# A fused decoder trunk on eight cores: each group's norm for the next stage emitted right after that group's last residual update

## The chip, the cores and the metric

One Trainium2 chip, all eight cores. Every core runs the same program on its own share: one prompt sequence of 2048 tokens and 16 of the 128 decode sequences (64 tokens). There is no communication between cores. The metric is the device time of the slowest core in microseconds, median of the runs.

## What is computed

Two layers of a decoder trunk with D = 1024, FFN width 2816, all of it preceded by RMSNorms:

```python
def rmsnorm(x, g):
    y = x * rsqrt(mean(x * x) + EPS)
    return y * g

def trunk_layer(x, p, ...):
    x = x + 0.5 * swiglu(rmsnorm(x, g_ffn1), w_ffn1_up, w_ffn1_down)
    z = rmsnorm(x, g_mix) @ w_in          # 6144 wide
    ...                                   # three mixers: spatial gate, short conv, pooling
    x = x + merged @ w_o
    x = x + 0.5 * swiglu(rmsnorm(x, g_ffn2), w_ffn2_up, w_ffn2_down)
    x = x + sigmoid(rmsnorm(x, g_ple) @ w_ple_gate) * (p @ w_ple_proj)
    return x
# after both layers: rmsnorm(x, g_final)
```

## The kernel before

**Tiles and groups.** The core's tokens are done in two tiles of 1024 prompt tokens; tile 1 also carries the 64 decode tokens. The residual stream lies transposed in SBUF, `xT` as 128 partitions by 8 chunks d of the model width by tokens, fp32; the normalised input of a stage is `hT`, bf16, in the same layout. The tokens of a tile are split into groups: two of 512 in tile 0; three of 384, 384 and 320 in tile 1. (Some steps of the mixer use 512, 512 and 64 there.)

**Stages.** A layer is the first FFN, the mixer, the second FFN and PLE (the gated input embedding). Every stage ends with a projection whose output chunk d = 0..7 is added to `xT`: in the FFN 22 matmuls per chunk and group (down, line 505 on), in the mixer 8 (`w_o`, line 902 on), in PLE 8 for the gate and 2 for the projection of p. In the FFN and the mixer chunk d is done for all groups before chunk d+1. PLE goes by pairs of chunks: group 0's d = 6 and 7, then group 1's, and so on. At the end of the second layer comes `store_y`: final norm in place, transposes by TensorE (line 954), copies to a staging buffer by ScalarE and VectorE, and stores.

**Statistics of the norm.** After each residual update `post_x_update` has ScalarE square the new chunk into a scratch (line 419), and queues a matmul with a matrix of 1/1024 (line 424) that adds the chunk's sum of squares to a PSUM bank kept for the group. The queue holds up to 8 such statistics matmuls back, so that TensorE does not wait for the square. `flush_stats()` at the end of a stage emits what is left.

**The norm itself** (`rmsnorm`, fused form). ScalarE takes a logarithm of the bank (line 452) and an exponential of minus half of it (line 455), into one `ms` and one `rstd` buffer that all groups share. For the first group a tiny logarithm (line 451) comes first, so that the load of the activation table runs early. VectorE then applies `rstd` and the gain in 8 instructions (line 462) that count as one step: whoever reads `hT` of that group waits for the eighth. Every stage begins with the norms of all groups in turn, then `warm(n)`: 50 (FFN, store), 70 (mixer) or 60 (PLE) matmuls of 128 columns on TensorE that compute nothing needed. The first FFN of a tile uses an unfused form of the norm.

**Order.** The program is a list of steps, each with an engine, reads and writes. A scheduler class turns reads and writes into semaphore waits; it never reorders. Each engine runs its steps in the order in which they were added. Steps of the same engine that write or read the same buffer also wait.

**Next stage's head.** The FFN begins with two slabs (two chunks of the hidden width) for group 0, then for group 1, and so on; 16 matmuls each (line 378), then SiLU on ScalarE (line 483) and a multiply on VectorE (line 485). The mixer begins with the u projection, 32 matmuls per group, and in tile 1 with transposes of loaded state ahead of it (line 587). PLE's items are gate matmuls, sigmoid (line 561), multiply (line 565), add to `xT` (line 567) and the square. PSUM has 8 banks: one per group for statistics, the other six or five in rotation. Weights come in slabs through four slots; POOL issues the load of a slot when its last reader is done. SP issues loads of x and p and all stores. During the first FFN's down projection one block of p is loaded and transposed after each chunk (line 534).

Of the kernel before, what the change touches and what calls it, by code (L numbers as in the profile page):

```python
# [13 lines left out]
L = 2  # L14
# [130 lines left out]
def build_nc():  # L145
# [34 lines left out]
    with ExitStack() as es:  # L180
# [226 lines left out]
        stat_bank = {}  # L407
        pending_stats = []

        def post_x_update(d, g, scratch):  # L410
            c0, n, _, gid = g[:4]
            cs = slice(c0, c0 + n)
            gi = [q[:2] for q in groups_now].index(g[:2])
            sb_i = stat_bank[gi]
            if scratch == "h":
                sq_ap, sq_res = hT[:, d, cs], ("h", gid, d)
            else:
                sq_ap, sq_res = R[:, d, cs], ("R", d, gid)
            S.add("act", lambda e, sq_ap=sq_ap, d=d, cs=cs: e.activation(out=sq_ap, in_=xT[:, d, cs], func=AF.Square),  # L419
                  reads=[("x", d, gid)], writes=[sq_res], name="fsq")  # L420

            def do_stat(sq_ap=sq_ap, sq_res=sq_res, sb_i=sb_i, n=n, d=d):
                def emit(e):
                    return e.matmul(banks[sb_i][:, :n], ones_bf[:], sq_ap, start=(d == 0), stop=(d == 7))  # L424
                S.add("pe", emit, reads=[sq_res, "ones_bf"], writes=[("bank", sb_i)], name="fstat")
            pending_stats.append(do_stat)
            if len(pending_stats) > 8:
                pending_stats.pop(0)()
# [41 lines left out]
        def ffn(l, which, groups, interleave=(), fused_in=False):  # L470
            gbase = G_FFN1 if which == 0 else G_FFN2
            interleave = list(interleave)
            for g in groups:
                rmsnorm(g, lambda c: vcol(l, gbase, c), fused=fused_in)
            warm(WARM_FFN)
            def up_item(f, g, wg, wu, sres):
                c0, n, _, gid = g[:4]
                cs = slice(c0, c0 + n)
                bg, bu = nb(), nb()
                pe_mm(bg, banks[bg][:, :n], [(wg[:, kk, :], hT[:, kk, cs]) for kk in range(8)], [sres, ("h", gid)], "up_g")  # L480
                pe_mm(bu, banks[bu][:, :n], [(wu[:, kk, :], hT[:, kk, cs]) for kk in range(8)], [sres, ("h", gid)], "up_u")
                ti = rotate("tmpA", 2)
                S.add("act", lambda e, ti=ti, bg=bg, n=n: e.activation(out=tmpA[ti][:, :n], in_=banks[bg][:, :n], func=AF.Silu),  # L483
                      reads=[("bank", bg)], writes=[("tmpA", ti)], name="silu")
                S.add("dve", lambda e, ti=ti, bu=bu, n=n, f=f, cs=cs: e.tensor_tensor(out=R[:, f, cs], in0=tmpA[ti][:, :n], in1=banks[bu][:, :n], op=ALU.mult),  # L485
                      reads=[("tmpA", ti), ("bank", bu)], writes=[("R", f, gid)], name="act")
            HEAD = 2
            head = [consume() for _ in range(HEAD)]
            for g in groups:
                for f in range(HEAD):  # L490
                    k, (wg, wu), sres = head[f]
                    up_item(f, g, wg, wu, sres)
            for f in range(HEAD):
                release(head[f][0])
            for f in range(HEAD, NF):
                k, (wg, wu), sres = consume()
                for g in groups:
                    up_item(f, g, wg, wu, sres)
                release(k)
            for d in range(8):  # L500
                k, (wd,), sres = consume()
                for g in groups:
                    c0, n, _, gid = g[:4]
                    cs = slice(c0, c0 + n)
                    b = nb()
                    pe_mm(b, banks[b][:, :n], [(wd[:, kk, :], R[:, kk, cs]) for kk in range(NF)],
                          [sres] + [("R", kk, gid) for kk in range(NF)], "down")
                    S.add("dve", lambda e, b=b, n=n, d=d, cs=cs: e.scalar_tensor_tensor(out=xT[:, d, cs], in0=banks[b][:, :n], scalar=0.5, in1=xT[:, d, cs],  # L508
                                                                                      op0=ALU.mult, op1=ALU.add),
                          reads=[("bank", b), ("x", d, gid)], writes=[("x", d, gid)], name="res")  # L510
                    post_x_update(d, g, "h")
                release(k)
                if interleave:
                    interleave.pop(0)()
            while interleave:
                interleave.pop(0)()
            flush_stats()
# [24 lines left out]
            return [("pT", t0) for t0 in range(c0, c0 + n, 128)] if n >= 128 else [("pT", c0)]  # L542

        def ple(l, tile, groups):
            for g in groups:
                rmsnorm(g, lambda c: vcol(l, G_PLE, c), fused=True)
            warm(WARM_PLE)
            for s4 in range(4):
                if s4 % 2 == 0:
# [2 lines left out]
                for g in groups:  # L552
                    for dd in range(2):
# [13 lines left out]
                        S.add("dve", lambda e, tb_=tb_, n=n, d=d, cs=cs: e.tensor_tensor(out=xT[:, d, cs], in0=xT[:, d, cs], in1=tmpB[tb_][:, :n], op=ALU.add),  # L567
                              reads=[("tmpB", tb_), ("x", d, gid)], writes=[("x", d, gid)], name="padd")
                        post_x_update(d, g, "R")
                release(k)  # L570
                if s4 % 2 == 1:
                    release(kp)
# [28 lines left out]
        def mixer(l, tile, groups, mgroups):  # L601
            pgroups = [g for g in groups if g[2] == "p"]
            sgroups = [g for g in groups if g[2] == "s"]
            for g in mgroups:
                rmsnorm(g, lambda c: vcol(l, G_MIX, c), fused=True)
            warm(WARM_MIX)
            if KDEBUG and tile == 1 and l == 0:
                S.add("sp", lambda e: e.dma_start(out=dbg_h, in_=hT[:, :, 1024:1088]), reads=[("h", groups[2][3])], dma_sem="dbg2", name="dbgh")
# [286 lines left out]
            for s4 in range(4):  # L895
                k, (wo,), sres = consume()
                for dd in range(2):
                    d = 2 * s4 + dd
                    for g in mgroups:
# [5 lines left out]
                        S.add("dve", lambda e, b=b, n=n, d=d, cs=cs: e.tensor_tensor(out=xT[:, d, cs], in0=xT[:, d, cs], in1=banks[b][:, :n], op=ALU.add),  # L905
                              reads=[("bank", b), ("x", d, gid)], writes=[("x", d, gid)], name="wores")
                        post_x_update(d, g, "h")
                release(k)
            flush_stats()

# [25 lines left out]

        def store_y(tile, groups):
            OFF = L * NV
            for g in groups:
                rmsnorm(g, lambda c: vec_sb[:, OFF + c:OFF + c + 1], final=True, fused=True)  # L940
            warm(WARM_FFN)
            blocks = [(yp[tile * 1024 + i * 128: tile * 1024 + (i + 1) * 128, :], i * 128, 128, i // 4) for i in range(8)]
            if tile == 1:
# [23 lines left out]
        for tile in range(2):  # L967
# [12 lines left out]
            def dumpx(i, groups=groups, tile=tile):  # L980
                if KDEBUG and tile == 0:
                    S.add("sp", lambda e: e.dma_start(out=dbg_xs[i], in_=xT[:, :, 0:64]), reads=xres(groups[0]), dma_sem=f"dx{i}", name="dumpx")
            for l in range(L):
                ffn(l, 0, mgroups, interleave=load_p(l, tile, groups), fused_in=(l > 0))
                dumpx(4 * l + 0)
                mixer(l, tile, groups, mgroups)
                dumpx(4 * l + 1)
                ffn(l, 1, mgroups, fused_in=True)
                dumpx(4 * l + 2)
                ple(l, tile, mgroups)  # L990
                dumpx(4 * l + 3)
            store_y(tile, mgroups)
        assert slab_state["next_use"] == len(slabs), (slab_state, len(slabs))

        S.finalize()
# [93 lines left out]
```

How the kernel before makes its waits and increments, by code:

```python
        def run(ename, e):  # L115
            waited = {}
            for op in per[ename]:
                need = {}
                for d in op.deps:
                    dop = ops[d]
                    if dop.dma_sem is not None:
                        key = ("dma", dop.dma_sem)
                    elif dop.eng == ename and ename not in SELF_SYNC:
                        continue
                    else:
                        key = ("eng", dop.eng)
                    if need.get(key, 0) < dop.count:
                        need[key] = dop.count
                for key, c in need.items():
                    if waited.get(key, 0) >= c:
                        continue
                    waited[key] = c
                    e.wait_ge(dma_sems[key[1]] if key[0] == "dma" else sems[key[1]], c)
                ins = op.emit(e)
                if op.dma_sem is not None:
                    lst = ins if isinstance(ins, (list, tuple)) else [ins]
                    assert len(lst) == op.ndma, (op.name, len(lst), op.ndma)
                    for i_ in lst:
                        i_.then_inc(dma_sems[op.dma_sem], 16)
                elif op.signals:
                    ins.then_inc(sems[ename], 1)
# [872 lines left out]
            @block.sync  # L1014
            def _(e):
                run("sp", e)
                for n_, c_ in S.dma_counts.items():
                    e.wait_ge(dsems[n_], c_)
```

## Time and profile before

| | |
|---|---|
| median of 3 runs | 3601.36 us (3599.07 to 3601.42) |
| profiled execution | 3602.24 us |
| its span, slowest core (core 1) | 3600.5 us (other cores 3589.5 to 3599.3) |
| TensorE busy | 3309.5 us, 92% |
| VectorE busy | 1266.1 us, 35% |
| ScalarE busy | 882.3 us, 25% |
| GpSimd busy | 706.4 us, 20% |
| mean granted TensorE clock | 0.966 to 0.969 |
| DMA | 250.63 MB, 70 GB/s |

Busy time is a sum over the span; the time of the kernel is set by what TensorE does and by what it waits for at the ends of stages. In the rows below, PE is TensorE, PEld its weight loads, DVE VectorE, ACT ScalarE. A granted clock of 1 is 2.4 GHz, 0.5 is 1.2 GHz.

### The profile page before, as it was taken

To read this page: it belongs to the slowest core of one execution; us is meant where nothing else is said; L and a number is where in the kernel's file an instruction comes from. 1 tells how busy PE (TensorE), PEld (TensorE's weight loads), DVE (VectorE), ACT (ScalarE), POOL (GpSimd) and SP (SyncE) were. 2 spreads that over 40 slices of the span, in tenths; PEclk is the share of its full clock that TensorE was granted. 3 is DMA by queue.
4 is the path that set the end of the run, shared out by engine and by line. 5 is a ranking of instruction groups with operands and counts; after the bars stand their busy time and mean duration, and the time that the engine had idled before them with its cause. 6 is when DMAs were issued, how large, how long until landed. Compare 5 with 4: busy or idle time off the path is not lost.

```text
span 3600.5 us, 53066 instructions; the slowest of 8 cores (3589.5 to 3600.5 us)
## 1 busy us (share of the span) xinstructions
PE 3309.5 (92%) x19381; PEld 1842.3 (51%) x19381; DVE 1266.1 (35%) x2158; ACT 882.3 (25%) x1687; POOL 706.4 (20%) x785
## 2 busy tenths in 40 slices
PE   4999899998999899998699979999989997999996
PEld 3445344443445344444566635666646663566653
DVE  2112844114212744114421275432252127543225
ACT  2113222113113322113311332221131133232113
POOL 1221321211221421211021141122012114111200
PEclk9999899999999899999999999999999999999999
DMA  5885575884795665884378564668547856556842
GB/s 105 75 87 64 63 76 59 76 79 50 71 87 64 65 71 60 77 84 50 105 76 82 70 67 49 69 62 79 55 47 71 85 65 66 54 62 64 80 50 62
DMA packets 797724, 250.63 MB, mean 70 GB/s; under 512 B 702078, under 2 KB 791550, under 8 KB 797440
## 3 DMA queue, kind: packets, MB, share of 16 engines
q0 software_dynamic: 783888, 220.51, 61.3%
q1 hardware_dynamic: 13584, 26.74, 2.4%
q8 instruction: 162, 2.65, 0.3%
q14 instruction: 90, 0.74, 0.1%
HBM read 458.28 MB, written 10.10 MB: 130 GB/s over the span
## 4 chain that ended last, share of the span: by engine, by line
PE 80%; DVE 10%; issue 3%; ACT 3%; DMA 2%; SPq 1%; DVEq 0%; ACTq 0%
PE bank L378 77%; DVE sb_hT L462 3%; DVE sb_lev L767 2%; PE bank L388 2%; DVE sb_xT L567 1%; DVE sb_tmpB L565 1%; DMA sb_stage<-xp 1%; ACT sb_tmpA L561 1%; PE bank L424 1%; DVE sb_xT L462 1%; DMA yp<-sb_stage 1%; ACT sb_rstd L455 0%; ACT sb_hT L443 0%; DVE sb_tmpB L711 0%; DVE sb_tmpB L853 0%
## 5 line engine op out<-in xcount | busy, mean ns | idle before, releaser
L378 PE MATMUL bank<-sb_hT,sb_slot 128*128 128x512 bf16 (+3 forms) x11200 | 2096.4, 346 | 88.5 <-DVE sb_hT L462 53.2
L378 PEld LDWEIGHTS bank<-sb_hT,sb_slot 128*128 128x128 bf16 x11200 | 1081.4, 99 | 1049.4 <-issue 162.5
L378 PE MATMUL bank<-sb_R,sb_slot 128*128 128x512 bf16 (+2 forms) x5120 | 978.6, 342 | 0.2
L378 PEld LDWEIGHTS bank<-sb_R,sb_slot 128*128 128x128 bf16 x5120 | 501.4, 98 | 410.9 <-issue 3.9
L485 DVE TENSOR_TENSOR sb_R<-sb_tmpA,bank 128x512 bf16<-128x512 f32 (+2 forms) x440 | 261.1, 594 | 963.6 <-PE bank L378 962.2
L357 POOL DMA_DIRECT2D sb_slot<-w_ffn_up x352 | 308.0, 881 | 1166.7 <-PE bank L378 1103.1
L483 ACT ACTIVATE sb_tmpA<-bank 128x512 f32<-128x512 f32 (+2 forms) x440 | 229.7, 523 | 996.0 <-PE bank L378 988.9
L419 ACT ACTIVATE sb_hT<-sb_xT 128x512 bf16<-128x512 f32 (+2 forms) x240 | 133.2, 555 | 654.0 <-DVE sb_xT L508 570.4
L357 POOL DMA_DIRECT2D sb_slot<-w_in x168 | 148.1, 897 | 729.8 <-PE bank L378 531.2
L508 DVE SCALAR_TENSOR_TENSOR sb_xT<-bank,sb_xT 128x320 f32<-128x320 f32 (+1 forms) x160 | 95.6, 598 | 553.5 <-PE bank L378 553.5
L877 ACT ACTIVATE sb_tmpA<-bank 128x512 f32<-128x512 f32 (+2 forms) x240 | 125.4, 523 | 378.8 <-PE bank L378 308.7
L462 DVE SCALAR_TENSOR_TENSOR sb_hT<-sb_xT,sb_vec_sb,sb_rstd 128x512 bf16<-128x512 f32 (+2 forms) x320 | 185.7, 652 | 88.5 <-ACT sb_rstd L455 87.1
L357 POOL DMA_DIRECT2D sb_slot<-w_ffn_down x64 | 85.9, 1342 | 459.2 <-PE bank L378 283.6
L885 DVE TENSOR_TENSOR sb_tmpA<-sb_tmpA,bank 128x512 f32<-128x512 f32 (+2 forms) x160 | 95.1, 594 | 185.3 <-PE bank L378 185.3
L400 PE MATMUL bank<-sb_ones_bf 128*128 128x128 bf16 x1425 | 96.1, 232 | 5.7 <-POOL sb_hist_c L259 3.5
L400 PEld LDWEIGHTS bank<-sb_ones_bf 128*128 128x128 bf16 x1425 | 92.1, 105 | 9.2 <-issue 7.2
L565 DVE TENSOR_TENSOR sb_tmpB<-sb_tmpA,bank 128x512 f32<-128x512 f32 (+2 forms) x80 | 47.5, 594 | 88.2 <-ACT sb_tmpA L561 70.2
L419 ACT ACTIVATE sb_R<-sb_xT 128x512 bf16<-128x512 f32 (+2 forms) x80 | 44.4, 555 | 124.1 <-DVE sb_xT L567 124.1
L905 DVE TENSOR_TENSOR sb_xT<-sb_xT,bank 128x512 f32<-128x512 f32 (+2 forms) x80 | 47.5, 594 | 71.5 <-PE bank L378 71.4
L882 DVE TENSOR_TENSOR sb_tmpB<-sb_tmpA,bank 128x512 f32<-128x512 f32 (+2 forms) x80 | 47.5, 594 | 68.6 <-PE bank L378 64.0
L926 PE MATMUL bank<-sb_ident,sb_stage 128*128 128x128 f32 (+1 forms) x136 | 19.7, 292 | 55.3 <-DMA sb_stage<-xp 54.5
L424 PE MATMUL bank<-sb_hT,sb_ones_bf 128*128 128x512 bf16 (+2 forms) x240 | 68.1, 342 | 0.2
(134 smaller groups left out, 1429.4 us busy)
## 6 DMA issues: line engine op xcount, KB each, us to landing
sb_slot<-w_ffn_up POOLq DMA_DIRECT2D x352, 256.0 KB, 5.5
sb_slot<-w_ffn_down POOLq DMA_DIRECT2D x64, 704.0 KB, 8.1
sb_slot<-w_in POOLq DMA_DIRECT2D x144, 256.0 KB, 6.3
sb_slot<-w_in POOLq DMA_DIRECT2D x24, 512.0 KB, 5.7
sb_stage<-xp SPq DMA_DIRECT2D x16, 512.0 KB, 4.2
sb_slot<-w_o POOLq DMA_DIRECT2D x16, 512.0 KB, 7.8
sb_slot<-w_ple_gate POOLq DMA_DIRECT2D x16, 512.0 KB, 5.9
yp<-sb_stage SPq DMA_DIRECT2D x16, 512.0 KB, 2.7
```

The costliest lines, as they stand in the source:

```text
L357: r.append(e.dma_start(out=v, in_=ap2d.rearrange("(k p) c -> p k c", p=128)))
L378: last = e.matmul(out_ap, lt, rh, start=(i == 0), stop=(i == n - 1))
L400: last = e.matmul(banks[b][:, 0:128], ones_bf[:], ones_bf[:], start=True, stop=True)
L419: S.add("act", lambda e, sq_ap=sq_ap, d=d, cs=cs: e.activation(out=sq_ap, in_=xT[:, d, cs], func=AF.Square), reads=[("x", d, gid)], writes ...
L424: return e.matmul(banks[sb_i][:, :n], ones_bf[:], sq_ap, start=(d == 0), stop=(d == 7))
L462: last = e.scalar_tensor_tensor(out=out, in0=xT[:, c, cs], scalar=gcol_fn(c), in1=rstd[ri][:, :n], op0=ALU.mult, op1=ALU.mult)
L483: S.add("act", lambda e, ti=ti, bg=bg, n=n: e.activation(out=tmpA[ti][:, :n], in_=banks[bg][:, :n], func=AF.Silu), reads=[("bank", bg)], w ...
L485: S.add("dve", lambda e, ti=ti, bu=bu, n=n, f=f, cs=cs: e.tensor_tensor(out=R[:, f, cs], in0=tmpA[ti][:, :n], in1=banks[bu][:, :n], op=ALU ...
L508: S.add("dve", lambda e, b=b, n=n, d=d, cs=cs: e.scalar_tensor_tensor(out=xT[:, d, cs], in0=banks[b][:, :n], scalar=0.5, in1=xT[:, d, cs], ...
L565: S.add("dve", lambda e, ti=ti, tb_=tb_, bp=bp, n=n: e.tensor_tensor(out=tmpB[tb_][:, :n], in0=tmpA[ti][:, :n], in1=banks[bp][:, :n], op=A ...
L877: S.add("act", lambda e, ti=ti, bgt=bgt, n=n: e.activation(out=tmpA[ti][:, :n], in_=banks[bgt][:, :n], func=AF.Sigmoid), reads=[("bank", b ...
L885: S.add("dve", lambda e, ti=ti, by=by, n=n: e.tensor_tensor(out=tmpA[ti][:, :n], in0=tmpA[ti][:, :n], in1=banks[by][:, :n], op=ALU.mult), ...
```

## The change

After the residual update of chunk d = 7 of a group, `maybe_early_norm` flushes the pending statistics and emits that group's norm for the next stage at once, ahead of the same chunk of the next group. The next stage then skips its own norms (`norm_done`). This holds at all boundaries but the first FFN of each tile, whose norm stays where it was. The warming matmuls stay at the start of the stages.

```diff
+        early_norm = [None]
+        norm_done = [False]
+
+        def maybe_early_norm(d, g):
+            if d == 7 and early_norm[0] is not None:
+                flush_stats()
+                early_norm[0](g)
+
         def ffn(l, which, groups, interleave=(), fused_in=False):
-            for g in groups:
-                rmsnorm(g, lambda c: vcol(l, gbase, c), fused=fused_in)
+            if not norm_done[0]:
+                for g in groups:
+                    rmsnorm(g, lambda c: vcol(l, gbase, c), fused=fused_in)
             warm(WARM_FFN)
...
                     post_x_update(d, g, "h")
+                    maybe_early_norm(d, g)
                 release(k)
...
         def ple(l, tile, groups):
-            for g in groups:
-                rmsnorm(g, lambda c: vcol(l, G_PLE, c), fused=True)
+            if not norm_done[0]:
+                for g in groups:
+                    rmsnorm(g, lambda c: vcol(l, G_PLE, c), fused=True)
...
                         post_x_update(d, g, "R")
+                        maybe_early_norm(d, g)
...
+            def mk(fn_col, final=False):
+                return lambda g: rmsnorm(g, fn_col, final=final, fused=True)
+            norm_done[0] = False
             for l in range(L):
+                early_norm[0] = mk(lambda c, l=l: vcol(l, G_MIX, c))
                 ffn(l, 0, mgroups, interleave=load_p(l, tile, groups), fused_in=(l > 0))
+                norm_done[0] = EARLY_NORM
+                early_norm[0] = mk(lambda c, l=l: vcol(l, G_FFN2, c))
                 mixer(l, tile, groups, mgroups)
+                early_norm[0] = mk(lambda c, l=l: vcol(l, G_PLE, c))
                 ffn(l, 1, mgroups, fused_in=True)
...
                 ple(l, tile, mgroups)
+            early_norm[0] = None
             store_y(tile, mgroups)
+            norm_done[0] = False
```

The mixer and `store_y` get the same condition around their norms, and the mixer's `w_o` loop the same call. Ahead of `ple`, `early_norm` is set to the next layer's first FFN norm, or after the last layer to the final norm, in place.

## Rows read from the trace of the kernel before

**Rows 1.** The page's chain by engine, and TensorE's waits: us in total, times, longest.
```profile
PE 80%; DVE 10%; issue 3%; ACT 3%; DMA 2%; SPq 1%; DVEq 0%; ACTq 0%
...
PE bank L378 <- DVE sb_hT L462: 53.2, 15, 5.2
```

**Rows 2.** Timeline, second FFN to PLE, layer 0, tile 0: start us, us, engine, line.
```profile
829.80 2.20 PE L424 MATMUL bank<-sb_hT,sb_ones_bf 128*128 128x512 bf16 x9
...
830.07 0.69 DVE L508 SCALAR_TENSOR_TENSOR sb_xT<-bank,sb_xT 128x512 f32<-128x512 f32 x1 [4.27 <-PE bank L378]
...
830.86 0.63 ACT L419 ACTIVATE sb_hT<-sb_xT 128x512 bf16<-128x512 f32 x1 [4.33 <-DVE sb_xT L508]
831.50 1.28 ACT L451 ACT_TABLE_LOAD   x1
...
831.84 3.51 PE L400 MATMUL bank<-sb_ones_bf 128*128 128x128 bf16 x60
...
832.91 0.67 ACT L452 ACTIVATE sb_ms<-bank,sb_epsb 128x512 f32<-128x512 f32 x1
...
834.48 5.39 DVE L462 SCALAR_TENSOR_TENSOR sb_hT<-sb_xT,sb_vec_sb,sb_rstd 128x512 bf16<-128x512 f32 x8 [3.72 <-ACT sb_rstd L455]
...
840.02 3.57 PE L378 MATMUL bank<-sb_hT,sb_slot 128*128 128x512 bf16 x8 [4.66 <-DVE sb_hT L462]
...
846.08 0.68 DVE L565 TENSOR_TENSOR sb_tmpB<-sb_tmpA,bank 128x512 f32<-128x512 f32 x1
```

**Rows 3.** Head of the second FFN, tile 0: timeline, and the window's busy times and granted clock.
```profile
597.83 20.41 PE L378 MATMUL bank<-sb_hT,sb_slot 128*128 128x512 bf16 x82 [5.22 <-DVE sb_hT L462]
...
597.80:603.00 5.20, 5.17 (x13) 1.84 (x14) 4.43 (x7) 2.11 (x3) 0.00 (x0) 0.50 0.00 0
```

**Rows 4.** Timeline, mixer to second FFN, layer 0, tile 1.
```profile
2341.55 1.76 PE L424 MATMUL bank<-sb_hT,sb_ones_bf 128*128 128x384 bf16 x9
...
2345.66 4.32 DVE L462 SCALAR_TENSOR_TENSOR sb_hT<-sb_xT,sb_vec_sb,sb_rstd 128x384 bf16<-128x384 f32 x8 [3.34 <-ACT sb_rstd L455]
...
2355.82 3.79 DVE L462 SCALAR_TENSOR_TENSOR sb_hT<-sb_xT,sb_vec_sb,sb_rstd 128x320 bf16<-128x320 f32 x8 [0.73 <-ACT sb_rstd L455]
...
2359.53 1.00 DVE L485 TENSOR_TENSOR sb_R<-sb_tmpA,bank 128x384 bf16<-128x384 f32 x2
...
2360.22 6.02 PE L378 MATMUL bank<-sb_hT,sb_slot 128*128 128x384 bf16 x40 [0.45 <-DVE sb_R L485]
```

**Rows 5.** Timeline, the warming block after PLE, layer 0, tile 1.
```profile
2669.51 5.54 PE L400 MATMUL bank<-sb_ones_bf 128*128 128x128 bf16 x50
```

**Rows 6.** Timeline, PLE of layer 0 to the FFN of layer 1, tile 0.
```profile
883.99 0.63 ACT L419 ACTIVATE sb_R<-sb_xT 128x512 bf16<-128x512 f32 x1 [1.68 <-DVE sb_xT L567]
...
886.78 0.63 ACT L419 ACTIVATE sb_R<-sb_xT 128x512 bf16<-128x512 f32 x1 [1.68 <-DVE sb_xT L567]
...
893.12 5.39 DVE L462 SCALAR_TENSOR_TENSOR sb_hT<-sb_xT,sb_vec_sb,sb_rstd 128x512 bf16<-128x512 f32 x8 [3.64 <-ACT sb_rstd L455]
...
898.65 7.67 PE L378 MATMUL bank<-sb_hT,sb_slot 128*128 128x512 bf16 x27 [3.81 <-DVE sb_hT L462]
```

**Rows 7.** Timeline, first FFN to mixer, layer 0, tile 1.
```profile
2029.01 0.33 PE L424 MATMUL bank<-sb_hT,sb_ones_bf 128*128 128x384 bf16 x1
...
2038.02 2.76 PE L378 MATMUL bank<-sb_hT,sb_slot 128*128 128x384 bf16 x16 [1.64 <-DVE sb_hT L462]
...
2043.86 12.41 PE L378 MATMUL bank<-sb_hT,sb_slot 128*128 128x384 bf16 x70 [3.08 <-ACT sb_cins L592]
```

**Rows 8.** Timeline, PLE of layer 0 to the FFN of layer 1, tile 1.
```profile
2659.85 0.52 ACT L419 ACTIVATE sb_R<-sb_xT 128x384 bf16<-128x384 f32 x1 [1.41 <-DVE sb_xT L567]
...
2681.87 3.79 DVE L462 SCALAR_TENSOR_TENSOR sb_hT<-sb_xT,sb_vec_sb,sb_rstd 128x320 bf16<-128x320 f32 x8 [0.67 <-ACT sb_rstd L455]
...
2686.27 10.03 PE L378 MATMUL bank<-sb_hT,sb_slot 128*128 128x384 bf16 x66 [1.09 <-DVE sb_R L485]
```

More of the change, by code:

```diff
@@ L26 @@
 WARM_CONV, WARM_NSTAT, WARM_XLD = 0, 30, 15
+EARLY_NORM = True
 class Op:
@@ L603, in mixer @@
             sgroups = [g for g in groups if g[2] == "s"]
-            for g in mgroups:
-                rmsnorm(g, lambda c: vcol(l, G_MIX, c), fused=True)
+            if not norm_done[0]:
+                for g in mgroups:
+                    rmsnorm(g, lambda c: vcol(l, G_MIX, c), fused=True)
             warm(WARM_MIX)
@@ L907, in mixer @@
                         post_x_update(d, g, "h")
+                        maybe_early_norm(d, g)
                 release(k)
@@ L938, in store_y @@
             OFF = L * NV
-            for g in groups:
-                rmsnorm(g, lambda c: vec_sb[:, OFF + c:OFF + c + 1], final=True, fused=True)
+            if not norm_done[0]:
+                for g in groups:
+                    rmsnorm(g, lambda c: vec_sb[:, OFF + c:OFF + c + 1], final=True, fused=True)
             warm(WARM_FFN)
@@ L982, in dumpx @@
                     S.add("sp", lambda e: e.dma_start(out=dbg_xs[i], in_=xT[:, :, 0:64]), reads=xres(groups[0]), dma_sem=f"dx{i}", name="dumpx")
+            OFFF = L * NV
+            def mk(fn_col, final=False):
+                return lambda g: rmsnorm(g, fn_col, final=final, fused=True)
+            norm_done[0] = False
             for l in range(L):
+                if EARLY_NORM:
+                    early_norm[0] = mk(lambda c, l=l: vcol(l, G_MIX, c))
                 ffn(l, 0, mgroups, interleave=load_p(l, tile, groups), fused_in=(l > 0))
+                norm_done[0] = EARLY_NORM
                 dumpx(4 * l + 0)
+                if EARLY_NORM:
+                    early_norm[0] = mk(lambda c, l=l: vcol(l, G_FFN2, c))
                 mixer(l, tile, groups, mgroups)
                 dumpx(4 * l + 1)
+                if EARLY_NORM:
+                    early_norm[0] = mk(lambda c, l=l: vcol(l, G_PLE, c))
                 ffn(l, 1, mgroups, fused_in=True)
                 dumpx(4 * l + 2)
+                if EARLY_NORM:
+                    if l + 1 < L:
+                        early_norm[0] = mk(lambda c, l=l: vcol(l + 1, G_FFN1, c))
+                    else:
+                        early_norm[0] = mk(lambda c: vec_sb[:, OFFF + c:OFFF + c + 1], final=True)
                 ple(l, tile, mgroups)
                 dumpx(4 * l + 3)
+            early_norm[0] = None
             store_y(tile, mgroups)
+            norm_done[0] = False
         assert slab_state["next_use"] == len(slabs), (slab_state, len(slabs))
```

## The prediction

> **What bounds the kernel now.** I read the chain that ended last first: TensorE carries 80% of it, VectorE 10%, and the DMA queues 2% [rows 1]. TensorE's list of waits comes next: the largest one inside the layers is for the gain-and-scale block of the norm (line 462), 53.2 us in 15 waits [rows 1]. Weights are nowhere in that list. So the end is TensorE's matmul time plus what each of the 16 boundaries between stages costs (first FFN to mixer, mixer to second FFN, FFN to PLE, PLE to the next layer's FFN or to the store; two layers, two tiles). The change touches those boundaries alone; the forecast is 16 small accounts.
>
> How one looks today is in [rows 2]. T is the end of the last projection, 829.80. Residual at T+0.27, square at T+1.06, the table load at T+1.70, logarithm at T+3.11, the apply block (8 instructions, 5.39 us) from T+4.68, TensorE's next matmul at T+10.22. The 60 warming matmuls (3.51 us) lie inside that wait. After it the head runs at half clock for a while: granted clock 0.50 (1.2 GHz) in 597.8 to 603.0 [rows 3]. 82 matmuls took 20.2 us where full rate (0.216 each) needs 17.7, so the head costs 2.5 us more. I call E the time from which TensorE could have run at full rate without a gap. After the mixer, tile 0, E = T+10.2+2.5 = T+12.7.
>
> **What the change does to the order.** Nothing is added to the arithmetic. Per group, the pending statistics, logarithm, exponential and the apply block are emitted before the next group's last projection. Each engine takes its queue in order: in [rows 4] the first FFN multiply (line 485) starts at 2359.53, as the third apply block ends (2355.82 + 3.79), although its inputs were ready before. Hence two new waits. On VectorE, the next group's residual stands behind an 8-instruction apply block. On TensorE, the flush puts that group's last statistic (which needs that residual) ahead of everything later, the warming block too. What used to run in parallel becomes a series: apply, residual, square, statistic, apply. Behind the waiting statistic on TensorE are the third group's projection, the warming block and the next stage's head.
>
> **Link lengths.** For 512 columns, from an apply's end to the next statistic's end: residual 0.69, square 0.63, statistic 0.2 and gaps, 1.8 us; to the next apply's start 3.6 (T+4.68 less the residual's 0.27 and about 0.9 of table load, which only the first group pays). For 384 columns, an apply takes 4.32 and starts 4.1 after T [rows 4]; the links are 1.5 and 3.1. T0 is the end of group 0's last projection.
>
> **Clock of the warming block.** It now follows a wait of 4 to 8 us. The head behind a wait of 5.2 us ran slow for 5 us [rows 3]. At 2669.51, 50 warming matmuls at low clock took 5.54 us, nearly all at the low clock, 0.107 each [rows 5], against 3.51 for 60 at the high one. I take 4 us slow, then full rate: 4.7 us for 50, 5.3 for 60, 5.8 for 70, and a head at full rate behind them. Bounds: all fast, 1.9 less each (the PE-bound boundaries are 14, 27 us in all); all slow, 0.65, 1.1 and 1.7 more, about 15 us in all.
>
> **Tile 0 (two groups of 512).**
> - FFN to mixer and FFN to PLE: T0 = T-4.96. Apply 0 ends T0+10.07, statistic 1 at T0+11.9, warming to T0+17.6, or +17.2 for PLE. Before: E = T0+17.7 and 17.1 for the two layers. The two transposes of p, hidden before, now add 0.4. Mixer twice: +1.1. PLE: its first multiply was at T+16.28 [rows 2], T0+21.2; now head 17.2 + 1.7 of matmuls + sigmoid's table load and sigmoid, 21.15. Twice: -0.2. The 4.75 us projection covers half of the early apply; that is why nothing is lost.
> - Mixer to FFN: the last projection is 8 matmuls, so T0 = T-1.94. E' = T0+11.9+4.7 = T+14.6, against 12.7: +3.7 for two.
> - PLE to FFN: PLE is paced by a ring of sigmoid, multiply, add, square, 2.79 us per item [rows 6]. S is the start of group 0's last square, 883.99. Apply 0 ends S+9.0. Group 1's two items, whose multiplies queue behind it, end at S+14.05 (2.2 and 2.79), statistic S+14.35, warming S+19.1. Before: 898.65 with 1.7 of slow head, S+16.3. +2.8. The sigmoid set is loaded again, then the logarithm's; the first hides beside the apply block, the second does not. Apply 1 ends S+22.9; it used to end S+20.7: +2.2 at the store.
> Tile 0: 9.6 us.
>
> **Tile 1 (384, 384, 320).** From T0: apply 0 ends 8.55, statistic 1 at 10.05, apply 1 from 11.7 to 16.0, statistic 2 at 17.4, apply 2 from 18.9 to 22.7.
> - Mixer to FFN: T0 = T-2.68. E' = 17.4+4.7 = T0+22.1 = T+19.4. Before, the stage stalled on VectorE's third apply and resumed at 2360.22 with 48 matmuls of 0.163 done [rows 4]: E = T+10.85. +8.6, twice: 17.2.
> - FFN to mixer: T0 = T-6.87. 17.4 + transposes of p 0.65 + warming 5.8 + state transposes 1.4 = T0+25.25 = T+18.4. Before: the head did 16 matmuls (2.6 us), stalled, and went on at 2043.86, again with about 1.4 of slow clock [rows 7]: E = T+13.65. +4.75, twice: 9.5.
> - FFN to PLE: first multiply T0+26.1 = T+19.2 against T+18.0: +1.3, twice 2.6.
> - PLE to FFN: S = 2659.85. Applies end S+7.6, S+19.3 and S+29.8; statistic 2 at S+23.3, E' = S+28.0. Before: 2686.27 less 48 matmuls, S+18.6 [rows 8]. +9.4. At the store the last apply ends 4.0 later (it ended S+25.8 [rows 8]), and the transposes behind the late warming block add 0.6: +4.6.
> Tile 1: 43.3 us. **Sum: 52.9.** The profiled execution took 3602.24 (span 3600.5), 0.9 above the median, so 3655.1 on it, 3654 on the median.
>
> Costed at nothing: SP's queue is not passed by any moved step. POOL's weight loads are released later by up to 12 us, but the slabs in question are used 10 us or more after the head; TensorE waits for no weights today. ScalarE's copies after the applies have room.
>
> **A rule against the trace.** ScalarE takes 12 more table loads (tile 0's two PLE stages 2 each, tile 1's 4 each). Rows price one at 1.28 us with nothing around it: the square ends 831.49, the load starts 831.50 and lasts 1.28, and the logarithm runs at 832.91, behind one tiny activation [rows 2]. The Trainium skill, "ScalarE: Activation LUTs", What ACT_TABLE_LOAD costs, counts about 1.38 us of drain on top, and its rule is to batch activations by set, which speaks against this change; by its figure the sum would be an estimated 17 us higher.
>
> **Rivals.**
> - Slow switches: an activation that changes its set waits for the ring to drain. The nearest row for such a price is the load's own length again, 1.28 us at each of 12: +15, 3669. For: in PLE the loads fall into a ring. Against: the gap of 0.01 us in [rows 2]. 0.10.
> - The warming block runs fast throughout (short waits, window luck): -27, 3627. For: nothing fixes how soon the clock falls. Against: [rows 3, 5] show it low behind waits as long as those to come. 0.10.
> - Faster: VectorE serves the next residual as soon as its bank is ready, ahead of the apply block or between two of its instructions. The statistics and the warming block would then be done by the time apply 0 ends, and the head would start at T0+10.2 at full clock, instead of E = T0+17.7 at tile 0's FFN boundaries and T0+14.7 at its mixers': 7.5 and 4.5 us, less with 384 columns, where the applies themselves bound the start; about 5 a boundary, 80 in all, 3521. It decides where the next residual is ready before the apply starts (T0+4.7); at the mixer it is (T0+3.9). Against: the apply is emitted ahead, and queues go in order [rows 4]. 0.02.
> - The change does little: the flags keep the norm where it was or the projections cover the apply everywhere, as tile 0's FFN does. 3601. Against: cover is 4.75 us in one kind of boundary, 1.7 in another, and chains need 10. 0.02.
> - Main case, the sum within about 14 us: 0.76.
>
> The range takes all-fast to slow switches: 3627 to 3675. Differences under 0.2% (7 us) cannot be told from none here. Faster 0.02, same 0.02, slower 0.96.
>
> **What would show it.** TensorE waiting for line 419's squares (statistics, line 424) for 4 to 8 us twice per boundary in tile 1; the waits for line 462 gone; 12 more table loads; applies of one boundary spaced 9 us apart at 512 columns (6.3 before); warming blocks longer, heads at clock 1. Wrong if tile 1's mixer boundary grows by less than 5 us, or if residuals run ahead of an apply.

## The result and the profile after

The change makes the kernel slower. The ratio after/before is 1.0117, with a 95% interval of 1.0103 to 1.0131: about 42 us on 3601. The runs behind it took 3642.5 to 3643.7 us. (Executions in which one die was granted a clock of only 0.81 to 0.91, here 3826.9 to 4193.8 us, are left out of this and every other ratio.) The profiled execution took 3647.29 us, its span 3645.5, and its eight cores 3628.9 to 3645.5 at clock 0.961 to 0.964 (before: 3589.5 to 3600.5 at 0.966 to 0.969). So every core is later, by 38 to 49 us, and the medians of both dies by 43.

The page of after: busy times (share of the span, instructions), the chain that ended last by engine, and two of the costliest groups (us busy, mean ns of one | idle before it).

```profile
PE 3321.1 (91%) x19381; PEld 1857.6 (51%) x19381; DVE 1265.8 (35%) x2158; ACT 898.9 (25%) x1699; POOL 706.3 (19%) x785
...
PE 80%; DVE 10%; ACT 3%; issue 3%; DMA 2%; SPq 0%; DVEq 0%; ACTq 0%
...
L433 PE MATMUL bank<-sb_hT,sb_ones_bf 128*128 128x512 bf16 (+2 forms) x240 | 70.1, 351 | 83.1 <-ACT sb_hT L428 83.1
L401 PE MATMUL bank<-sb_ones_bf 128*128 128x128 bf16 x1425 | 115.3, 256 | 5.2 <-POOL sb_hist_c L260 3.5
```

TensorE runs as many instructions as before, and the chain's shares look the same as in [rows 1]: shares don't tell where 42 us went. (In after, line 424's statistics are line 433, 419's squares 428, 462's applies 471, 378's matmuls 379, 400's warming 401.) Two lines do tell. TensorE's busy time grew by 12 us net, and the 1425 warming matmuls alone by 19: they took 96.1 us before and 115.3 now. And the list of TensorE's waits on core 1 (us in total, times, longest) has two leaders where [rows 1] had line 462:

```profile
PE bank L433 <- ACT sb_hT L428: 83.2, 24, 7.6
PE bank L433 <- ACT sb_R L428: 53.0, 24, 4.4
```

The first did not exist before, when the statistics' idle time was 0.2 us; the second was less than half as large, in the same list of before:

```profile
PE bank L424 <- ACT sb_R L419: 20.5, 12, 2.4
```

The 53.2 us for line 462 are gone from the list. TensorE no longer waits for the apply blocks: it waits for the square in front of a statistic, which stands behind the apply.

The hand-over whose account was largest, mixer to second FFN in layer 0, tile 1, core 1 (timeline: start us, us, engine, line):

```profile
2348.04 1.38 PE L433 MATMUL bank<-sb_hT,sb_ones_bf 128*128 128x384 bf16 x8
...
2352.27 4.32 DVE L471 SCALAR_TENSOR_TENSOR sb_hT<-sb_xT,sb_vec_sb,sb_rstd 128x384 bf16<-128x384 f32 x8 [3.40 <-ACT sb_rstd L464]
2356.51 0.55 DVE L919 TENSOR_TENSOR sb_xT<-sb_xT,bank 128x384 f32<-128x384 f32 x1
...
2357.81 0.48 PE L433 MATMUL bank<-sb_hT,sb_ones_bf 128*128 128x384 bf16 x1 [6.56 <-ACT sb_hT L428]
...
2358.08 2.34 PE L379 MATMUL bank<-sb_R,sb_slot 128*128 128x320 bf16 x8
...
2359.76 4.32 DVE L471 SCALAR_TENSOR_TENSOR sb_hT<-sb_xT,sb_vec_sb,sb_rstd 128x384 bf16<-128x384 f32 x8 [2.70 <-ACT sb_rstd L464]
...
2365.18 0.43 PE L433 MATMUL bank<-sb_hT,sb_ones_bf 128*128 128x320 bf16 x1 [4.75 <-ACT sb_hT L428]
...
2365.40 4.83 PE L401 MATMUL bank<-sb_ones_bf 128*128 128x128 bf16 x50
...
2366.96 3.79 DVE L471 SCALAR_TENSOR_TENSOR sb_hT<-sb_xT,sb_vec_sb,sb_rstd 128x320 bf16<-128x320 f32 x8 [2.49 <-ACT sb_rstd L464]
...
2370.06 0.65 PE L379 MATMUL bank<-sb_hT,sb_slot 128*128 128x384 bf16 x3
```

Read it from T0 = 2348.04, the end of group 0's last projection. The apply starts at +4.2. The next group's residual (line 919) had its bank by then, and starts only as the apply ends, 0.1 us before its modelled end. TensorE stands 6.56 us for the square behind that residual, and 4.75 us for the next. Only then come the 50 warming matmuls, 4.83 us with nothing beside them that the head waits for, and the head starts at +22.0. In [rows 4] TensorE resumed for good at 2360.22 with 48 of the head's matmuls done, which is worth a start at full rate at T0+13.5 (there T0 is 2338.87).

### The profile page after: what moved, and what is told of

It reads as the page before. It is cut to its first block, busy times and chain, and to the rows that moved or that the text cites. A ratio compares the mean times of both kernels' runs of the same rounds, so it can differ in the third digit from the quotient of the medians.

```text
span 3645.5 us, 53049 instructions; the slowest of 8 cores (3628.9 to 3645.5 us)
## 1 busy us (share of the span) xinstructions
PE 3321.1 (91%) x19381; PEld 1857.6 (51%) x19381; DVE 1265.8 (35%) x2158; ACT 898.9 (25%) x1699; POOL 706.3 (19%) x785
## 4 chain that ended last, share of the span: by engine, by line
PE 80%; DVE 10%; ACT 3%; issue 3%; DMA 2%; SPq 0%; DVEq 0%; ACTq 0%
PE bank L379 74%; DVE sb_hT L471 2%; PE bank L401 2%; DVE sb_lev L781 2%; PE bank L389 2%; DVE sb_xT L579 1%; DVE sb_tmpB L577 1%; DMA sb_stage<-xp 1%; PE bank L433 1%; ACT sb_tmpA L573 1%; DMA yp<-sb_stage 1%; DVE sb_xT L471 1%; DVE sb_tmpB L725 1%; ACT sb_hT L452 0%; ACT sb_hT L428 0%
## 5 line engine op out<-in xcount | busy, mean ns | idle before, releaser
L401 PE MATMUL bank<-sb_ones_bf 128*128 128x128 bf16 x1425 | 115.3, 256 | 5.2 <-POOL sb_hist_c L260 3.5
L401 PEld LDWEIGHTS bank<-sb_ones_bf 128*128 128x128 bf16 x1425 | 111.6, 118 | 9.2 <-issue 7.2
L433 PEld LDWEIGHTS bank<-sb_hT,sb_ones_bf 128*128 128x128 bf16 x240 | 23.5, 98 | 111.8 <-issue 94.8
L433 PE MATMUL bank<-sb_R,sb_ones_bf 128*128 128x512 bf16 (+2 forms) x80 | 27.1, 380 | 54.7 <-ACT sb_R L428 54.7
```

The source lines that it names most:

```text
L401: last = e.matmul(banks[b][:, 0:128], ones_bf[:], ones_bf[:], start=True, stop=True)
```

## The same accounts on all cores

The traces can be cut at marks that every version has: the end of the last SiLU of each FFN, of the mixer's last sigmoid, and of the PLE's middle sigmoid. The length of each step against the same step of before, the median of eight cores, in us, the two layers added; the last two lines give the sum and what the ratio says. (The start, before the first mark, is left out: it differs by up to 12 us between cores and executions with no change there.)

```
              forecast after  ffn   mixer flush flush  held  stats
                              only  only  PLE   only   apply late
                              e1    e2    e11   e5     e6    e8
tile 0
FFN->mixer       1.1   -4.8  -4.3  -2.5  -4.6    3.3  -12.4  -7.5
mixer->FFN       3.7    4.6  -0.1   4.3   0.1    1.8   -9.4  -4.7
FFN->PLE        -0.2   -1.3   1.1   0.4   0.0    3.5   -4.0  -2.2
PLE->next FFN    2.8    3.8   1.7   1.7   6.4    6.5    0.8   1.7
PLE->store       2.2    2.3  -0.2   0.1   5.0    3.8   -0.5   0.4
tile 1
FFN->mixer       9.5    7.3   7.1  -2.1  -1.9    3.3   -6.1  -2.0
mixer->FFN      17.2   17.0   0.0  17.6   0.0    6.1    2.6   3.3
FFN->PLE         2.6   -1.5  -1.5   0.4   0.3    6.8  -10.0  -5.5
PLE->next FFN    9.4    9.2   0.1   0.1   5.3    5.2    0.0   0.1
PLE->store       4.6    4.0   0.4   0.5   5.3    6.0    0.5   0.3
sum             52.9   40.7   4.4  20.3  16.0   46.2  -38.4 -16.1
by the ratio           42     4.3  20.5  17     58    -36   -15
```

The noise of such a step can be read from runs that leave it as it was. It is 0.1 to 0.5 us at most marks; but FFN->mixer shows -4.6 and -1.9 in e11, -2.5 and -2.1 in e2, and -1.2 and +1.1 in e10 (experiment 4), where nothing before the mixer's end changed, and tile 0's PLE->next FFN shows +1.7 in e1 and e2 and +2.8 in e10. Executions scatter there by some microseconds, and every column is set against the one profiled execution of before.

A mark nearer to the hand-over is steadier: the end of the mixer's first activation (line 620 before, 634 in after). In e2, e10 and e11 its median over eight cores lies within 0.4 us of before in every tile and layer. In after it is +0.2 and +0.4 in tile 0 and +3.5 and +3.9 in tile 1. So the hand-over from FFN to mixer costs about 0.6 us in tile 0 and 7.4 in tile 1; what the step shows beyond that lies inside the mixer and is not told apart from the scatter.

## Experiments

**1. The change at one kind of boundary at a time (e1, e2, e3).** Each keeps the early norm after the FFNs (shown), after the mixers, or after the PLEs alone:

```diff
+EARLY_AT = {'ffn': True, 'mix': False, 'ple': False}
...
-                if EARLY_NORM:
-                    early_norm[0] = mk(lambda c, l=l: vcol(l, G_MIX, c))
+                early_norm[0] = mk(lambda c, l=l: vcol(l, G_MIX, c)) if EARLY_AT['ffn'] else None
...
-                norm_done[0] = EARLY_NORM
+                norm_done[0] = EARLY_AT['ffn']
```

> Early norm kept at the ends of the FFNs only (8 of the 16 boundaries); mixer and PLE hand over as before. Theory A (the loss is a series made by two in-order queues, worst where the last projection is short): these 8 boundaries sum to +3 us in the comparison of stage marks, so about 3604. Rival B (any early flush and apply costs about the same, some 2.6 us a boundary): 8 x 2.6, about 3622. Rival C (the loss is the 12 extra table loads, all at PLE): 3601.

> Early norm kept at the end of the mixers only (4 boundaries, 8-matmul projections). Theory A: 2.5 us each in tile 0 and 8.2 each in tile 1, 21.5 in all, about 3623. Rival B: 4 x 2.6, about 3612. Rival C: 3601.

> Early norm kept at the end of PLE only (4 boundaries; all 12 extra table loads are here). Theory A: 2.2 and 2.4 in tile 0, 9.3 and 4.0 in tile 1, about 18, 3619. Rival B: 3612. Rival C: the whole loss, 3643.

Measured: e1 1.0012 (1.0001 to 1.0023), +4.3 us; e2 1.0057 (1.0043 to 1.0072), +20.5 us. e3 has no ratio: one run can be compared, 3621.4 us, about +20; in its profile the cores of die 0 took 3605.6 to 3621.1, their median 17 us over that of before. 4.3 + 20.5 + 17 to 20 is 42 to 45: the parts add up to the whole, and in the table e1 and e2 stay in their own rows. The accounts by boundary can be taken one by one.

**2. The warming block (e4, e7).** e4 takes it out of after wherever the norm is early; e7 takes it out of before at the same places.

```diff
-            warm(WARM_FFN)
+            if not norm_done[0]:
+                warm(WARM_FFN)
```

> The changed kernel without the warming matmuls at the boundaries whose norm is early (the first FFN of a tile keeps its own). Theory A: the warming block stands behind the last statistic, so its 3.5 to 5.8 us are on the path; without it the head starts at once at the low clock and loses 1.5 to 2.5. About 2.7 to 3.8 less at each of 12 to 14 boundaries, 30 to 43 in all: 3600 to 3613. Rival (the clock is what costs, and the block earns its place): 3643 or more.

> The kernel before without the warming matmuls at the boundaries where the changed kernel's norm is early. There the block lies inside the wait for the apply, so theory A expects no gain from leaving it out, 3600 to 3612 (heads that now start warm may start at the low clock). Rival (the block costs its own time wherever it stands): 30 to 40 less, about 3565.

Measured: e4 1.0030 (1.0018 to 1.0043), about 3612, 31 us less than after. e7 0.9998 (0.9951 to 1.0044): an interval of 17 us either way, which rules out the 30 to 40 us less of the rival; its lowest three runs, 3597.6 to 3600.7, lie where those of before do. Without the block the same head of the mixer's hand-over starts right behind the statistic and runs slowly (e4, core 3, timeline):

```profile
2345.72 0.43 PE L433 MATMUL bank<-sb_hT,sb_ones_bf 128*128 128x320 bf16 x1 [4.77 <-ACT sb_hT L428]
...
2345.95 1.47 PE L379 MATMUL bank<-sb_hT,sb_slot 128*128 128x384 bf16 x4
```

Four matmuls in 1.47 us, against 0.163 each at full rate. Yet it starts at T0+17.4 (T0 is 2328.56 here), 4.6 us sooner than in after, and the marks of this hand-over come 2.4 us sooner (+6.1 per layer, after +8.5). So once the block is on the path it pays back only half of itself. In before the same matmuls lay in a wait and cost nothing that e7 could show.

**3. The flush alone (e5, e11).** The change calls the flush of the statistics before the next group's last projection, to have them for the early norm. e5 keeps that call and leaves the norm where it was; e11 does so in the PLE alone.

```diff
+        def maybe_flush(d):
+            if d == 7:
+                flush_stats()
...
                     post_x_update(d, g, "h")
+                    maybe_flush(d)
```

> The kernel before, with the pending statistics flushed after chunk 7 of every group, as the change does, but with the norms where they were. Theory A (it is VectorE's queue, the apply ahead of the residual, that makes the series): TensorE alone waits about 0.3 us at each first flush and 1.3 at later ones, hidden in part, within 8 us of before, 3601 to 3609. Rival (the flush itself, statistics ahead of the next projection on TensorE, is the cost): most of the 42 us, 3630 or more.

> The kernel before with one addition: in PLE the pending statistics are flushed after chunk 7 of every group. No norm is moved, no table load added. If the flush alone is what PLE's hand-over pays (TensorE may not run ahead into the next group's items, so the ring of sigmoid, multiply, add, square runs dry), it costs what e3 cost with its early norms and 12 extra table loads: about 20 us, 3621, as e5's marks at PLE say (6.8, about 2, 5.3, 7.4). If apply blocks or table loads are the cost there: below 8, 3609 or less.

Measured: e5 1.0161 (1.0122 to 1.0199). My expectation, that the flush is nearly free and that the loss is all in the apply's place, missed by far. The ratio says +58, but two of the six runs, 3663.9 and 3676.9, are long on cores 4 and 5 alone (3655.7 to 3675.2 us; 3630.4 to 3648.6 in the other runs). The other four took 3644.8 to 3651.1, +44 to +50; the steps of the profiled execution's eight cores say +46, and its span, 3644.2, says +44. So the flush alone costs as much as the whole change. e11: 1.0047 (1.0035 to 1.006), +17, in total what the whole early norm costs in the PLE (e3).

The trace of e11 shows why (PLE to FFN, tile 0, core 0):

```profile
880.73 0.63 ACT L419 ACTIVATE sb_R<-sb_xT 128x512 bf16<-128x512 f32 x1 [1.68 <-DVE sb_xT L567]
...
881.51 0.59 PE L424 MATMUL bank<-sb_R,sb_ones_bf 128*128 128x512 bf16 x1 [2.42 <-ACT sb_R L419]
...
881.89 3.62 PE L378 MATMUL bank<-sb_hT,sb_slot 128*128 128x512 bf16 x8
...
885.60 0.60 ACT L561 ACTIVATE sb_tmpA<-bank 128x512 f32<-128x512 f32 x1 [4.24 <-PE bank L378]
```

The statistic waits for its square, as the last ones of the stage do in before too (20.5 us in 12). Before, TensorE had done group 1's last projection well ahead of it, and the ring went on at its 2.79 us per item [rows 6]. Now that projection stands behind the statistic, on a clock that has dropped (8 matmuls in 3.62 us; full rate is 0.216 each), and the sigmoid starts 4.9 us after the square did. In before it started 0.5 us after the square of 883.99 [rows 6]:

```profile
884.52 0.58 ACT L561 ACTIVATE sb_tmpA<-bank 128x512 f32<-128x512 f32 x1
```

What the flush takes away is TensorE's lead over the two slower engines, once per group that follows another.

At the mixer the lead is short anyway. In e5's trace (core 3, the same hand-over of tile 1) the statistics wait 0.20, 1.42 and 1.30 us:

```profile
2349.91 0.32 PE L428 MATMUL bank<-sb_hT,sb_ones_bf 128*128 128x384 bf16 x1 [0.20 <-ACT sb_hT L423]
...
2352.96 0.32 PE L428 MATMUL bank<-sb_hT,sb_ones_bf 128*128 128x384 bf16 x1 [1.42 <-ACT sb_hT L423]
...
2355.67 0.30 PE L428 MATMUL bank<-sb_hT,sb_ones_bf 128*128 128x320 bf16 x1 [1.30 <-ACT sb_hT L423]
```

The flush costs 3.05 us there per layer, of 8.5 in after.

**4. The apply's place (e6, e10, e13).** e6 keeps the early statistics, logarithm and exponential after the FFNs and mixers, but holds each apply block back until the next group's last residual has been emitted; the PLE is as before. The first `release_apply()` emits the block of the group before, behind the residual that has just been emitted.

```diff
+                release_apply()
                 early_norm[0](g)
+                if g[:2] == groups_now[-1][:2]:
+                    release_apply()
...
+            if hold:
+                held.append(do_apply)
             else:
-                S.add("dve", apply, reads=xres(g) + [("rstd", ri), "vec"], writes=[("h", gid)], name="napply")
+                do_apply()
```

> Early norm at the FFN and mixer boundaries with one thing changed: logarithm and exponential stay early, but a group's apply block is emitted behind the next group's last residual update and square; PLE hands over as before. Theory A: the series is cut and the head can start when apply 0 ends. Worked as in the prediction: 3.8 us less than before at each of tile 0's four FFN boundaries, about 3 at tile 1's four, 2 at the four mixers', 35 in all: about 3567, below both kernels. Rival (the flush or the shared exponential buffer keeps the series): 3600 or more.

Measured: 0.9899 (0.9882 to 0.9917), -36 us, 3563: faster than before and after. The same hand-over as above, core 3 of e6:

```profile
2311.93 1.38 PE L437 MATMUL bank<-sb_hT,sb_ones_bf 128*128 128x384 bf16 x8
...
2315.25 0.55 DVE L934 TENSOR_TENSOR sb_xT<-sb_xT,bank 128x384 f32<-128x384 f32 x1 [2.49 <-PE bank L380]
...
2316.09 4.32 DVE L481 SCALAR_TENSOR_TENSOR sb_hT<-sb_xT,sb_vec_sb,sb_rstd 128x384 bf16<-128x384 f32 x8 [0.29 <-ACT sb_rstd L474]
...
2316.56 0.32 PE L437 MATMUL bank<-sb_hT,sb_ones_bf 128*128 128x384 bf16 x1 [1.42 <-ACT sb_hT L432]
...
2321.54 0.42 PE L437 MATMUL bank<-sb_hT,sb_ones_bf 128*128 128x320 bf16 x1 [3.56 <-ACT sb_hT L432]
...
2321.76 5.21 PE L402 MATMUL bank<-sb_ones_bf 128*128 128x128 bf16 x50
...
2326.80 1.46 PE L380 MATMUL bank<-sb_hT,sb_slot 128*128 128x384 bf16 x8
```

The residual now runs at 2315.25, before the apply. The wait of 6.56 us is 1.42, and the head starts at T0+14.9 instead of T0+22.0. The third group's residual still stands behind the first apply (the bank was ready sooner), hence the 3.56. On core 1, TensorE's waits for these squares are 32.2 us in 24 in place of 83.2, and its waits for the applies 13.5 in place of the 53.2 of [rows 1]:

```profile
PE bank L437 <- ACT sb_hT L432: 32.2, 24, 3.6
...
PE bank L380 <- DVE sb_hT L481: 13.5, 8, 3.8
```

e10 is e2 with the apply held, so the mixer's hand-over alone:

> As e2 (early norm at the end of the mixers only), with the apply held behind the next group's last residual. Theory (the apply ahead of the residual is most of the mixer boundaries' loss): from e2's +20.5 us to about -6, since e6's stage marks at these four boundaries are -4.7 twice and +1.5 twice: 3595. Rival (the flush is most of it): at least +7.6, the sum of e5's marks there, 3609 or more.

Measured: 1.0040 (0.9996 to 1.0084), from runs that scatter: five took 3596.6 to 3600.9, three more 3622.1 to 3646.0, long on cores of die 1 alone. So whether e10 is faster than before stays open; against e2 (3618.4 to 3624.4) the five are some 21 us faster. The marks say where: mixer->FFN is -4.66, -4.74, +1.59 and +1.36 us, where e2, with the apply ahead, has 1.81, 2.46, 8.84 and 8.75. Holding the apply is worth 6.5 to 7.4 us per hand-over, by the medians of eight cores, 28 us in all. Summed over all steps of the table's kind e2 has 20.3 and e10 -2.5; the 5 us between this difference of 23 and the 28 lie in the other steps, some of which scatter.

e13 is e6 without the mixer's early norm in tile 1 (`if EARLY_AT['mix'] and tile == 0`), the one place where e6 still loses (+1.3 per layer).

> e6 with the early norm of the mixer kept in tile 0 only, since e6's marks at tile 1's two mixer boundaries are 1.5 us above before: 3 us less than e6, about 3560. Rival (those marks are of the projections' flush, which the next stage gives back): 3563 or more.

Measured: 0.9896 (0.9882 to 0.9909), 3562.4; 0.8 us from e6, which the intervals do not tell apart. By the marks the two steps from mixer to FFN are back at 0.0 and the next ones are still -5.0 and -4.6 (e6: -5.0 twice), so most of the 1.3 per layer is gained, and is too little for the total to show.

**5. Later statistics (e8).** As e6, but the norm's ScalarE steps come one projection later, so that TensorE keeps its lead; the table load is taken early. The edit is against after.

```diff
-                flush_stats()
-                early_norm[0](g)
+                i = [q[:2] for q in groups_now].index(g[:2])
+                if i == 0:
+                    tbl_done[0] = True
...
+                else:
+                    while len(pending_stats) > 1:
+                        pending_stats.pop(0)()
+                    early_norm[0](groups_now[i - 1])
+                if i == len(groups_now) - 1:
+                    flush_stats()
+                    early_norm[0](g)
```

> As e6, but nothing is flushed ahead of a projection: the last statistic of group i, its logarithm, exponential and apply are emitted behind the last residual of group i+1; only the table load stays at group 0. Theory now (two costs: the apply ahead of the residual, taken out by e6, and the flush, which e5 showed by itself: 0.7 us per boundary in tile 0, 3.1 in tile 1): a part of the flush is still in e6, so 1 us less at each of six boundaries in tile 0 and 1 to 3 at each of six in tile 1, 3545 to 3555. Rival (in e6 the flush is already hidden beside the applies): 3563, the same as e6.

Measured: 0.9959 (0.9944 to 0.9974), -15 us: a miss, and 21 us behind e6. FFN to PLE, tile 0, core 3 of e8, and then of e6:

```profile
805.81 4.91 PE L380 MATMUL bank<-sb_R,sb_slot 128*128 128x512 bf16 x22
...
814.14 5.39 DVE L483 SCALAR_TENSOR_TENSOR sb_hT<-sb_xT,sb_vec_sb,sb_rstd 128x512 bf16<-128x512 f32 x8 [2.62 <-ACT sb_rstd L476]
...
819.68 3.57 PE L380 MATMUL bank<-sb_hT,sb_slot 128*128 128x512 bf16 x8 [3.56 <-DVE sb_hT L483]
```

```profile
818.33 4.91 PE L380 MATMUL bank<-sb_R,sb_slot 128*128 128x512 bf16 x22
...
824.90 0.38 PE L437 MATMUL bank<-sb_hT,sb_ones_bf 128*128 128x512 bf16 x1 [1.67 <-ACT sb_hT L432]
825.12 3.51 PE L402 MATMUL bank<-sb_ones_bf 128*128 128x128 bf16 x60
...
829.48 1.89 PE L380 MATMUL bank<-sb_hT,sb_slot 128*128 128x512 bf16 x8 [0.85 <-DVE sb_hT L481]
```

Here the projection is long (22 matmuls, 4.91 us). e8's statistic and logarithm stand behind it, and its apply starts 8.3 us after the projection did (in e6, where the residual is what holds it, 5.6: 823.95). Counted from the end of group 0's last projection (805.59 and 816.28) the heads start after 14.1 and 13.2 us. But e8's waits 3.56 us behind the warming block, and then runs at half rate, 3.57 for 8; e6's waits 0.85, and its head takes 1.89. A late norm is late by itself, and it opens a wait behind the warming block. In tile 0 of core 3 that wait is 2.79 us from FFN to mixer, 4.03 from mixer to FFN and 3.56 here; in e6 it is 0.07, 1.41 and 0.85. The marks come 2.5, 2.4 and 0.9 us per layer later than e6's: at the first two the whole difference is paid, in the PLE only a part of it. Of the 22 us between the two kernels' sums 11 are these; another 9 are FFN->mixer and FFN->PLE in tile 1 (4.2 and 4.4).

## Why the prediction was right, and where it was not

Right: slower, inside the range, at 42 us for a sum of 52.9. Taken by its own steps:

**The series on the hand-over.** Forecast for mixer to FFN, tile 1: apply 0 ends T0+8.55, statistic 1 at 10.05, apply 1 from 11.7, statistic 2 at 17.4, full rate from 22.1. The rows above: 8.55, 10.25, 11.72, 17.57, 22.0. The link lengths read from [rows 2, 4] held, and with them 17.2 us forecast against 17.0. The applies of tile 0's first hand-over start 9.1 us apart (308.51 and 317.63 on core 1), as the signs had it. The waits for the squares were 4 to 8 us twice per boundary at the mixer only (6.56 and 4.75); behind the FFNs of tile 1 the first was 4.3 and the second 2.2 to 2.5. In the PLE the forecast statistic at S+14.35 came at S+14.6, by after's row for core 1, whose S is 880.99:

```profile
894.97 0.59 PE L433 MATMUL bank<-sb_R,sb_ones_bf 128*128 128x512 bf16 x1 [2.21 <-ACT sb_R L428]
```

**Sum, FFN to PLE in tile 1: the step that failed.** Forecast +2.6 for the two layers, measured -1.5. The step is "Clock of the warming block": "I take 4 us slow, then full rate". After's windows on core 1 (length, then busy times of PE, PEld, DVE, ACT, POOL, granted clock, DMA share, GB/s), the mixer's warming block, that of FFN to PLE, and the third group's projection ahead of the latter:

```profile
2365.40:2370.10 4.70, 4.70 (x52) 4.70 (x51) 3.14 (x7) 1.00 (x2) 0.00 (x0) 0.58 0.32 32
2626.10:2629.50 3.40, 3.40 (x62) 3.40 (x62) 1.87 (x5) 1.00 (x2) 0.00 (x0) 1.00 0.44 73
2618.88:2623.50 4.62, 4.62 (x23) 2.69 (x21) 2.95 (x6) 1.10 (x2) 0.00 (x0) 0.67 0.00 0
```

Behind the FFN the third group's projection is long, 22 matmuls. It runs slowly itself (4.6 us) but inside the series of applies, where it delays nothing, and the clock is back before it ends. The block behind it then runs at 1.00 (2.4 GHz), 3.5 us for 60 and not 5.3. That this is the term shows from core to core: where the block took 5.0 us all the same (core 6 in both layers, core 4 in the first) the step is +0.6, and on the others -0.8 (-0.7 once). Tile 0's two blocks there took 4.7 us on most cores, against the same 5.3, which is about the 1.1 by which that row lies under its forecast. Behind the mixer that projection is 8 matmuls, 2.34 us, and the block is granted 0.58. The rival "all fast" was thus true at one of the boundaries, for a reason it did not name. The long projection alone is no such reason: from FFN to mixer in tile 1 it stands at the same place, and the clock is back there too before it ends, but falls again behind the next wait (2.2 us), and the 70 warming matmuls took 5.0 to 5.7 us on most cores, at 0.78 on core 1 in layer 0. What makes the difference is not shown. In tile 0 the mixer's block stayed low throughout, 5.50 us for 50, as the upper bound had it (4.6 against 3.7 for the two).

**FFN to mixer.** Forecast 1.1 and 9.5; measured -4.8 and 7.3 over the whole step, but +0.6 and +7.4 at the mixer's first activation. So the hand-over itself came out 2.6 us under the forecast, and in tile 1 the warming block is a part of that: it took 5.0 to 5.7 us and not 5.8, and on cores 4 and 6 in the first layer 4.1, where the mark is +2.2 in place of about +3.5. The other 5.5 us lie in the stretch that scatters. In the table the sum is 12.2 us under the forecast: 5.2 of them from FFN to PLE, 8.1 from FFN to mixer (2.6 at the hand-over), and 1.0 the other way in the remaining rows.

**Why it costs: half right.** The prediction put two waits in a series, the residual behind the apply (VectorE) and the last statistic ahead of all later work (TensorE), and priced them together. At the mixer of tile 1 the price came out (17.2 against 17.0); the shares were not what I then expected of the runs. At the mixer the apply's place is the larger part (e2 against e10: 28 us over four hand-overs). In the PLE the flush alone costs 17 us, as much in total as the early norm does (17 to 20, e3): the working counted the multiplies behind the apply there, and not that TensorE had a lead to lose. The totals agree, the steps do not. The flush alone (e11) costs 6.4 and 5.0 in tile 0 and 5.3 and 5.3 in tile 1; after has 3.8, 2.3, 9.2 and 4.0. So the early norm adds 4 us to the flush at tile 1's PLE->next FFN, where it is worst, and takes some back at the others (less certain at tile 0's PLE->next FFN, which scatters by as much). Over all boundaries the flush costs 44 us or more, and from FFN to PLE the early ScalarE and VectorE work gives it all back (3.5 and 6.8 with the flush alone, -1.3 and -1.5 in after); from FFN to mixer in tile 1 it does not (3.3 and 7.3). That after loses 42 us and e5 loses as much is thus no sign that the early apply is harmless. I had read "only the order changed" as "only VectorE's order matters".

**Slow switches: fell.** There are the 12 more table loads forecast (line 561 had 4 before; lines 573 and 461 have 10 and 6 now). Each takes 1283 ns, and nothing is lost around one, as in the PLE of tile 1 on core 1 of after:

```profile
2691.01 0.52 ACT L464 ACTIVATE sb_rstd<-sb_ms 128x384 f32<-128x384 f32 x1
2691.55 1.28 ACT L573 ACT_TABLE_LOAD   x1
2692.85 0.44 ACT L573 ACTIVATE sb_tmpA<-bank 128x320 f32<-128x320 f32 x1
```

The exponential ends at 2691.53, the load starts 0.02 us later, and the sigmoid right after its end; behind each of the 53 loads of this core the next activation starts within 0.02 us. The Trainium skill ("ScalarE: Activation LUTs", What ACT_TABLE_LOAD costs) puts about 1.38 us of drain on top of each; the trace disagrees. The rival's 3669 us is some 25 above the measured time. (That e11, with no load added, loses as much in total as e3, with all 12, proves little, since their steps differ.)

**Faster by residuals running ahead: fell as emitted, and held when made so.** The rival said that VectorE would serve the next residual first and gave 3521. The queue went in order, [rows 4] and the rows above. e6 makes nearly that order by hand, outside the PLE, and gets 36 of its 80 us. A part of what the rival left out is the flush; how the rest divides was not tested. **Little change** fell by the ratio.

**What stays open.** How the PLE's loss in after divides between the flush, the multiplies behind the apply and the table loads: only the flush was taken by itself. What the one `rstd` buffer costs: in e6's hand-over the second exponential waits 2.94 us for the first apply (line 474 for line 481), and two buffers were not tried. Why the warming block's clock differs between like boundaries. A held apply in the PLE was not tried; nor was a version that keeps TensorE's lead in the mixer and flushes in the FFN alone.

## What to carry to other kernels

Moving work earlier in program order makes it an obstacle on every in-order queue it passes: place each engine's share of it separately. The ScalarE part could go early here, the VectorE block had to stay behind the neighbour's residual (7 us per hand-over of the mixer), and the flush on TensorE had to be paid for in lead. Before adding a synchronising flush, look how far the fast engine is ahead at that point, for that lead is what is spent. Clock-warming matmuls are free only inside a wait that something else sets (nothing in before, 31 us in after): when a wait moves, they have to move with it.

## What the runs showed of the hardware

A low clock rose again during slow, useful work, not only during warming matmuls. In after, core 1, the 22 projection matmuls from 2618.88 took 4.6 us: the granted clock was 0.50 until 2621 and 1.00 from 2622 on, and the 60 matmuls behind them ran at 1.00, across a wait of 2.5 us. Behind the mixer's 8 projection matmuls in 2.34 us the 50 warming ones had 0.58. That the clock stays up across a wait is not certain: from FFN to mixer 22 projection matmuls in 4.8 us ended at 1.00 as well, a wait of 2.2 us followed, and the 70 warming matmuls had 0.78. In e8 on core 3 the block from FFN to PLE in tile 1 took 3.51 us in one layer (1.00) and 5.14 in the other (0.66), behind the same wait of 3.76.

A low clock also turned up inside the PLE's ring, where in e11 8 matmuls behind a run of waits of up to 2.4 us took 3.62 us, at a granted clock of 0.50 throughout.

A core's mean granted clock is no gauge of the time: e6 had 0.973 to 0.977, before 0.966 to 0.969 and after 0.961 to 0.964, but e5, as late as after, had 0.965 to 0.967.

An activation-table load costs its own 1283 ns here: the activation behind one starts within 0.02 us of its end, at all 53 loads of after's core 1.
